# Down projections of a feed-forward layer as seven block products, their weight sums on GpSimd

**Profiler page.** The page is one execution under the profiler, slowest core; times in us unless marked ns, Lnnn a source line. Parts: engine busy times, 40 slices in busy tenths (PEclk is TensorE's granted clock), DMA queues, the critical chain, the costliest instruction groups (busy, mean ns, idle before and its releaser), DMA issues.

```text
span 2879.5 us, 46750 instructions
## 1 busy us (share of the span) xinstructions
PE 2843.6 (99%) x18154; PEld 2660.1 (92%) x18154; DVE 2111.6 (73%) x4054; ACT 1190.2 (41%) x2213; POOL 347.3 (12%) x436
## 2 busy tenths in 40 slices
PE   8999999999999999999999999999999999999998
PEld 5999999978789999999999998798887988999998
DVE  5898987766768989778878775755737467866856
ACT  5433535254656334356344344223232134533433
POOL 1100003130021000021000022202112024000001
PEclk9999999999999999999999999999999999999999
DMA  6544343521014433324433332333223231422221
GB/s 257 146 151 135 103 132 112 184 76 49 23 45 128 157 116 108 122 88 113 125 105 107 92 96 92 112 96 125 66 88 117 81 128 41 108 74 88 77 85 67
DMA packets 94238, 303.52 MB, mean 105 GB/s; under 512 B 10753, under 2 KB 21281, under 8 KB 93121
## 3 DMA queue, kind: packets, MB, share of 16 engines
q1 hardware_dynamic: 67328, 223.03, 23.9%
q0 software_dynamic: 21296, 63.58, 8.1%
q10 hardware_dynamic: 5392, 13.92, 1.3%
HBM read 285.14 MB, written 7.49 MB: 102 GB/s over the span
## 4 chain that ended last, share of the span: by engine, by line
PE 88%; DVE 6%; ACT 2%; issue 2%; DMA 1%; POOL 1%; ACTq 0%; DVEq 0%; POOLq 0%
PE ps L2558 29%; PE ps L2591 19%; PE ps L2739 13%; PE ps L2425 11%; PE ps L2453 2%; PE ps L3131 2%; PE ps L3122 2%; PE ps L2503 2%; PE ps L2832 1%; PE ps L2440 1%; PE ps L3104 1%; PE ps L2789 1%; PE ps L2510 1%; PE ps L2754 1%; PE ps L2531 1%
## 5 line engine op out<-in xcount | busy, mean ns | idle before, releaser
L2591 PE MATMUL ps<-g,w 128*128 128x320 f32 x4224 | 624.9, 308 | 0.0
L2591 PEld LDWEIGHTS ps<-g,w 128*128 128x128 f32 x4224 | 620.6, 187 | 0.8
L2558 PE MATMUL ps<-h,w 128*128 128x320 f32 x3744 | 580.1, 310 | 4.1 <-DVE swu L1837 3.6
L2558 PEld LDWEIGHTS ps<-h,w 128*128 128x128 f32 x3744 | 557.7, 188 | 5.7 <-DVE swu L1837 4.9
L2558 PE MATMUL ps<-e,w 128*128 128x320 f32 x2808 | 437.3, 309 | 0.0
L2558 PEld LDWEIGHTS ps<-e,w 128*128 128x128 f32 x2808 | 418.2, 188 | 0.3 <-DMA e<-tsum 0.3
L1557 DVE TENSOR_TENSOR w<-raw,w 128x1024 fp32r<-128x1024 f32 (+1 forms) x243 | 276.9, 1144 | 160.8 <-ACT w L920 144.6
L2739 PE MATMUL ps<-w,h 128*128 128x512 f32 x1596 | 367.5, 391 | 0.1
L2739 PEld LDWEIGHTS ps<-w,h 128*128 128x128 f32 x1596 | 298.1, 188 | 62.7 <-ACT rg L1495 1.0
L933 ACT ACTIVATE w<-w2s 128x512 fp32r<-128x512 f32 x312 | 193.9, 630 | 275.1 <-DVE w2s L1709 84.8
L920 ACT ACTIVATE w<-raw 128x1024 fp32r<-128x1024 f32 x123 | 128.9, 1061 | 264.3 <-PE ps L2425 131.0
(11 more groups left out here) (309 smaller groups left out, 3681.1 us busy)
## 6 DMA issues: line engine op xcount, KB each, us to landing
raw<-in_ws SPq DMA_DIRECT2D x303, 512.0 KB, 3.8
cond<-in_ada POOLq DMA_DIRECT2D x80, 512.0 KB, 3.9
raw<-in_ws SPq DMA_DIRECT2D x96, 384.0 KB, 3.2
raw<-in_ada SPq DMA_DIRECT2D x32, 512.0 KB, 3.6
cond_em<-in_ada POOLq DMA_DIRECT2D x16, 512.0 KB, 3.9
e<-tsum POOLq DMA_DIRECT2D x12, 640.0 KB, 6.3
ada<-in_ada SPq DMA_DIRECT2D x5, 1024.0 KB, 17.9
rst<-in_state ACTq DMA_DIRECT2D x4, 1024.0 KB, 4.9
```

Of the source, the lines that this page charges most:

```text
L2558: mm = pe.matmul(ps[:, 4 * s + bank, 0:HT], w2[:, at // 2, wi, c:c + P], rhs(k, ri), start=start and k + wi + ri == 0, stop=(k == 3 and wi ...
L2591: mm = pe.matmul(pair_half(pr, half), w2[:, slot_of(n), wi, c:c + P], half_of(g2[:, k, ri, :], half), start=k + wi + ri == 0, stop=(k == n ...
```

**Timings so far.**

- median of 3 runs: 2879.82 us (2879.76 to 2881.73)
- profiled execution: 2881.3 us, its span 2879.5 us
- PE busy: 2843.6 us (99%)
- DVE busy: 2111.6 us (73%)
- ACT busy: 1190.2 us (41%)
- POOL busy: 347.3 us (12%)
- granted TensorE clock, mean: 0.997

**Task.**

```python
def _swiglu(h, w13, w2):
    a, b = jnp.split(h @ w13, 2, axis=-1)
    return (jax.nn.silu(a) * b) @ w2

def _ffn_sublayer(x, mod, s, g, w13, w2):
    return x + 0.5 * mod[:, :, 3 * s + 2] * _swiglu(_modulate(x, mod, s, g), w13, w2)
...
    for l in range(DEPTH):
        ...
        xp = _ffn_sublayer(xp, mp, 0, norm_g[l, 0], ffn_w13[l, 0], ffn_w2[l, 0])
        ...
        xp = _ffn_sublayer(xp, mp, 2, norm_g[l, 2], ffn_w13[l, 1], ffn_w2[l, 1])
```

**Patch.** In rounds 1 and 2 (the second and third) of the last feed-forward layer, the down projection is done with seven block products too, for each pair of output tiles (*down item* p = 0 to 3): the 2 x 2 blocks are the two output tiles, hidden tiles 0 to 2 against 3 to 5, and the two halves of the tokens. A product is 9 matmuls, an item 63.

- The right-hand operands need sums of g. When the second half of hidden tiles 0 to 2 and 3 to 5 is known, DVE makes one operation for each of the first three pairs of the round and three for each of the last three (`sums_value`), ACT four copies (`sums_high`) and DVE four low parts (`sums_low`) for each k = 0, 1, 2 (hidden tile k with hidden tile k + 3). For k = 0 and 1 these stand in pairs 4 and 5 of the round, for k = 2 at the start of the first down item.
- The weight parts are 128x384 here. All four weight sums, of the down items and also of the pairs 6 to 18, are POOL's now.
- DVE adds the results onto x from u2, v and the banks (`seven_down`).
- PE's first down item does what needs no sum of k = 2 first.
- Buffers for the sums lie in 12,288 bytes below the others, so the others move up by that; the scratch for POOL's transfers is given as 4096 bytes.

The diff, cut to its core (rename of counters, slot bookkeeping and buffer placement left out):

```diff
+DOWN7 = ((3, 1), (3, 2))
+LOW_BYTES = 12288
...
+def pool_sums(q, f):
+    return any(q == l and (F0[r] <= f <= F0[r + 1] or f // FT and (f - FT) // 4 == r) for l, r in DOWN7)
...
+        if (q, r) in DOWN7:
+            for p in range(4):
+                for m in range(7):
+                    take(("product", seventh(q, down_item(r, p)), m, down_block(q, r, 2 * p)), 1)
+            continue
...
# POOL, behind t_lows(3)
+            for f in seven_items(3):
+                if pool_sums(3, f):
+                    first_weight_sum(pool, 3, f, block_of(3, f))
+                    second_weight_sum(pool, 3, f, block_of(3, f))
+                    fourth_weight_sum(pool, 3, f, block_of(3, f))
+                    third_weight_sum(pool, 3, f, block_of(3, f))
...
# ACT, seven_products
+                if (q, r) in DOWN7 and u > 3:
+                    sums_high(q, r, u - 4)
+                act.wait_ge(c12_done, ug + 1)
...
+                if end:
+                    first_half_high(f, u)
+                if end and not last:
+                    sums_high(q, r, u - 3)
...
+            def sums_high(q, r, k):
+                act.wait_ge(t_val, T_VALUES + g_sums(q, r, k))
+                for v in range(3):
+                    act.activation(g_part(v, k, 0), g_value(v, k), ACT.Copy)
+                act.activation(g_part(3, k, 0), g_value(3, k), ACT.Copy).then_inc(t_hi, 1)
+            def seven_down(q, r, p):
+                f, s = down_item(r, p), p % 2
+                sg, nxt = seventh(q, f), following(q, f)
+                first_result(sg, s)
+                left_high(*nxt, 0)
+                second_result(sg, s)
+                for m in range(1, 7):
+                    left_high(*nxt, m)
...
# DVE
+            def sums_value(q, r, u):
+                ...
+                if u < 3:
+                    first_sum_step[k] = mark(dve.tensor_tensor(g_value(0, k), second_half, first_half, ALU.subtract))
+                    return
+                ...
+                dve.tensor_tensor(g_value(2, k), g_value(3, k), second_half, ALU.subtract)
+                second_sum_step = mark(dve.tensor_tensor(g_value(1, k), second_half, g_value(0, k), ALU.subtract))
+                dve.wait_ge(dve_step, second_sum_step)
+                dve.tensor_tensor(g_value(3, k), first_half, g_value(1, k), ALU.subtract).then_inc(t_val, 1)
+            def seven_down(q, r, p):
+                ...
+                if p == 0:
+                    sums_low(q, r, 2)
+                left_low(*nxt, 0)
+                second_value(sg, s)
+                left_low(*nxt, 1)
+                x_first = mark(add(m, 1, u2))
+                left_low(*nxt, 2)
+                dve.wait_ge(p_copied, 2 * sg + 2)
+                dve.wait_ge(left_free, 5 * sg + 5)
+                dve.tensor_tensor(v, v, bank(3), ALU.add).then_inc(v_done, 1)
+                x_second = mark(add(m + 1, 1, u2))
+                add(m, 1, bank(2))
+                left_low(*nxt, 3)
+                add(m + 1, 1, v).then_inc(c22_done, 1)
+                left_low(*nxt, 4)
+                left_low(*nxt, 5)
+                add(m, 0, bank(0)).then_inc(x_upd, 1)
+                left_low(*nxt, 6)
+                c21 = mark(dve.tensor_tensor(u2, u2, bank(3), ALU.add))
+                add(m + 1, 0, u2).then_inc(x_upd, 1)
...
# PE, seven_down, first item
+                if p == 0:
+                    multiply(0, 0, first_half, True)
+                    pe.wait_ge(t_lo, NFFN + g_sums(q, r, 1))
+                    multiply(1, 2, sum_of(0), True, range(2))
+                    multiply(2, 1, sum_of(1), True, range(2))
+                    multiply(4, 3, sum_of(2), True, range(2))
+                    pe.wait_ge(p_copied, 2 * sg + 1)
+                    multiply(5, 0, late_first, False, range(2))
+                    pe.wait_ge(t_lo, NFFN + g_sums(q, r, 2))
+                    multiply(1, 2, sum_of(0), True, range(2, 3))
+                    ...
+                pe.wait_ge(v_done, sg + 1)
+                multiply(6, 3, sum_of(3), False)
...
-    nc = bacc.Bacc("TRN2", target_bir_lowering=False, num_devices=1)
+    nc = bacc.Bacc("TRN2", target_bir_lowering=False, num_devices=1, dynamic_dma_scratch_size=4096)
```

More of the change, by code:

```diff
@@ L567, in product, with part_cols @@
         def product(q, f, m):
-            r = max(r for r in range(len(ROUNDS)) if F0[r] <= f)
-            return ("product", seventh(q, f), m, pair_block(q, r, f - F0[r]))
+            return ("product", seventh(q, f), m, block_of(q, f))
+        def part_cols(f):
+            return 384 if f >= FT else 512
         def wait_slot(engine, q, key):
@@ L1076, in seven_products @@
                 nf, f, n = ROUNDS[r], F0[r] + u, pair_block(q, r, u)
-                sg, s = seventh(q, f), u % 2
+                sg, ug, s = seventh(q, f), paired(q, f), u % 2
                 d = down_block(q, r, 0)
-                last = u + 1 == nf
+                end = u + 1 == nf
+                last = end and (q, r) not in DOWN7
+                nxt = None if last else following(q, f)
                 def first_half_high(f, u):
@@ L1818, in seven_products @@
                 nf, f, n = ROUNDS[r], F0[r] + u, pair_block(q, r, u)
-                sg, s = seventh(q, f), u % 2
-                last = u + 1 == nf
+                sg, ug, s = seventh(q, f), paired(q, f), u % 2
+                end = u + 1 == nf
+                seven = (q, r) in DOWN7
+                last = end and not seven
                 d = down_block(q, r, 0)
-                nxt = (q, f + 1, n + 2)
+                nxt = None if last else following(q, f)
                 u2, v = swu[:, s, :], swu[:, 2, :]
@@ L1859, in seven_products @@
                     first_half_out(f - 1, n - 2, 1 - s)
+                if before and seven:
+                    sums_value(q, r, u - 1)
                 if first:
@@ L1903, in seven_products @@
                     left_low(*nxt, 3)
+                if seven and u > 3:
+                    sums_low(q, r, u - 4)
                 dve.wait_ge(v_done, sg + 1)
@@ L1937, in ffn @@
                         break
+                    if (q, r) in DOWN7:
+                        for p in range(4):
+                            seven_down(q, r, p)
+                        continue
                     nxt = (q, F0[r + 1], pair_block(q, r + 1, 0))
```

220 lines of the change are left out of this document (179 added, 41 removed).

**Predicted.** PE was taken as the bound, busy 2843.6 of 2879.5 us. Per round, 13.75 us of new waits less 5.28 gave +8.5; two rounds, +16.9, gave 2896.7, taken as 2897 us; range 2870 to 2907.

**After the run.** Run time stayed within half a per cent, up by 0.44%.

The changed kernel takes 2893.9 us (median of four runs, 2893.1 to 2896.3), against 2880.8 for the kernel before in runs beside it: 1.0044 of it, 95% interval 1.0032 to 1.0056. It is slower by 0.44%; 2897 was forecast. The profiled execution took 2894.6 us with a span of 2892.8, which is 13.3 more than the 2879.5 before.

A forecast was written before the change was run, and what follows sets the result against it.

The forecast's parts named there:

- 36 matmuls less: Down items of one round: 63 matmuls in place of 72 in each of four, saving 5.28 us.
- pair 4: Fifth pair of a round: new sums of g and held DVE operations delay the fourth value; PE waits 1.4 us.
- pair 5: Sixth pair of a round: DVE starts 3.4 us late, fourth value ends at 12.4 instead of 10.56; 1.85 us.
- first down item: Start of the down stretch: a DVE, ACT, DVE chain makes it end near 16.2 instead of 9.24; 6.9 us.
- second and third item: Down stretch: DVE's own work plus holds by POOL make each 0.8 us late.
- fourth item: Last of the down stretch: DVE 2.0 us late, since its successor has 512 columns.
- The price of a held instruction: A POOL sum meeting queued DVE work costs DVE 1.1 us (512 columns) or 0.85 us (384).
- the third rival: First down item: PE's 4.4 us wait lowers the clock, 36 matmuls cost up to 5.3 us more; 2904 us, 8%.
- The adds onto x: Down items: DVE's adds reading SBUF counted as held by POOL, without a row; otherwise the sum is 3.2 us lower.
- No holds, but the chain stays: Rival: POOL does not hold DVE, the first down item still ends at 13.0 instead of 9.24; 2877 us, 17%.
- PE stays the bound: Rival: POOL sums fall beside PSUM operations or waits, PE's work hides the chain; 2869.3 to 2873 us, 20%.
- The smaller scratch for POOL's transfers: Transfers into e: taken at nothing; up to 76 us if each of 12 were late by its own 6.3 us.

The follow-up runs named there:

- e1: Changed kernel with all four weight sums of each pair and down item back on DVE, seven block products kept; 2884.9 us.
- e3: Changed kernel with POOL writing a constant in place of each weight sum, all waits and other instructions kept; 2880.5 us.
- e3b: Changed kernel with POOL copying the first of its two tensors in place of each weight sum, everything else kept; 2880.6 us.
- e10: e8 plus DVE's buffer-freeing add onto x earlier in down items, and second and fourth values ahead of next sums in three pairs behind; 2906.7 us.
- e6: Down projections as in the kernel before, only the weight sums of the two rounds' pairs on POOL, moved buffers and smaller scratch kept; 2880.9 us.
- e4: Changed kernel with ACT copying the first down item's bank 0 ahead of the high parts of the third k block's sums; 2894.5 us.
- e5: e1 with the third k block's first three sums and their parts made earlier, ACT's and PE's order following; 2884.5 us.
- e8: e5 with DVE adding the fourth value first in down items 2 to 4, ahead of the next item's sums and low parts; 2888.6 us.
- e11: e10 with the fourth value later in the second and third pair behind a down stretch, and ACT's bank 0 and 2 copies earlier there; 2880.0 us.
- e9: e1 with only the fourth value of each down item added earlier, the chain ahead of the first item unchanged; 2897.6 us.

**Why the prediction was right.**

Direction and size held, 2893.9 against 2897, and the cause named for most of it, POOL and DVE taking turns, was shown by e1 (9 of the 13 us go with the sums back on DVE) and e3 (all 13 go when POOL reads nothing). That the total came so near is luck in part: two terms were too long, and a fall of the clock that the sum had put at nothing made up for much of it. By its terms, us for the second round (the first is counted, the others are read from PE's starts):

| step | predicted | measured |
|---|---|---|
| 36 matmuls less | -5.28 | -5.28 (counted) |
| pair 4 (pair 10 of the trace) | 1.4 | 0.33 |
| pair 5 (pair 11) | 1.85 | 1.82 |
| first down item | 6.9 | 6.46 |
| second and third item | 0.8 each | 0.58, 0.60 |
| fourth item | 2.0 | 2.20 |
| sum | +8.5 | +6.7 |

- *The price of a held instruction* was right where it was paid: in pair 10 four DVE operations of 0.49 to 0.69 us took 1.59, 1.48, 1.79 and 1.39, a loss of 0.7 to 1.1 each, 3.9 in all where 4.4 to 4.6 were taken. The rule behind it, that both must read two tensors, was too narrow: e3b shows that one is enough on POOL's side. The three POOL instructions of the earlier trace rows are squares of one tensor, not sums, so that row alone did not show that an add with a bank of PSUM escapes a sum; the 0.47 us beside the second sum does.
- *Pair 4* was the term that was mis-sized. DVE began its queue at 0.9, not 1.4, and lost 0.6 less to holds, so that the fourth value ended at 10.7 instead of 12.0 and PE waited 0.33. Pair 10 thus shows no bracket, where one of 1 to 2 us was announced.
- *Pair 5* came out at its size in another place, which is luck. DVE began its queue 4.05 us behind the start of product 0 (3.4 worked out), and its fourth value ended at 11.4 (12.4). But the wait stands ahead of product 3, not 6; it had pushed product 6 back to 12.4, which then waited for nothing. ACT copies banks 0 and 2 only behind the high part of pair 10's last half, for which it waits 2.59 us for DVE. The prediction followed DVE's line to the fourth value and not ACT's: the same miss that made e10 the slowest kernel.
- *The first down item*: bank 0 was copied 6.7 us after its start (8.3 said), the low parts were there at 8.2 (9.6), and product 6 started at 14.4 (14.8). The idle time for bank 0 was 2.66 us, not the 3 to 5 announced. The chain was 1.4 us shorter, and the clock took that back: it fell as the third rival had it, to 0.81 and 0.76, and the 27 matmuls between the two waits took 5.76 us where 3.96 are due. That rival, worth 8%, was in part inside the likeliest case, whose sum had nothing for it. Matmuls at 0.31 us, the price it had taken, would have cost 2.6 more than the 1.8 measured. (Its 5.3 us for 36 matmuls is twice 0.1467 each; at 0.31 they would be 5.9.)
- *The adds onto x*, left open for want of a row, are held: 0.93 us for two that take 0.67 with PSUM as their source, and 0.68 out of SBUF in e1, where POOL has no sums. The Trainium skill (SBUF — State Buffer, section "SBUF: two separate sides") names no opcode, and asks two SBUF inputs of VectorE but of GpSimd only that it reads SBUF; these rows agree, and so does the copy in e3b.
- *No holds, but the chain stays* (2877) was nearly e3: 2880.5, with 5.7 us of chain and clock where 3.8 were worked out. *PE stays the bound* is refuted by e1 and e3 alike: even without POOL, 2.4 to 2.6 us of idle stand at the first down item.
- *The smaller scratch for POOL's transfers* cost nothing: e<-tsum lands in 6.3 us as before, and e6 has it at 2880.9.

What e4, e5 and e8 to e11 add: the wait at the first down item was never one instruction's place. When it was moved, in e5, e8, e9 and e10, another turned up one item, then one pair later, released by DVE or by an ACT copy that DVE had delayed, mostly with a fall of the clock. That it is each time the same arrears of DVE is a reading of the queues; e11, which leaves 1.8 us of it, fits.
